# Layer-1 attention: prompt and cache scores contracted over 80 rows instead of 64

### What does this kernel compute?

```
s_loc = einsum('bqhd,bikhd->bhqik', qr, kb) * scale + bias      # 8 rows of the window
s_ctx = einsum('bqhd,blhd->bhql', qr, k_ctx) * scale            # 512 cached tokens
p = softmax(concatenate([s_loc, s_ctx], axis=-1))
out = einsum(p_loc, vb) + einsum(p_ctx, v_ctx)
```

### What was edited?

"p" and "c" units contract over partitions 0 to 79 as "l" units do. The sums stay the same because at least one side of each product is zero on partitions 64 to 79: `pen` and `qoh` get 512 leading columns of zeros for the prompt, and GpSimd clears both key buffers of the cache, `Kc`, once. The transfers of `pen` and `qoh` now count on the semaphore of the cache keys and are awaited ahead of the first unit of pairs 0 and 1 (before, all four heads' together ahead of unit 2 of pair 0).

```diff
-    d_pen = din("pen", [16, 1472])
-    d_qoh = din("qoh", [16, 1024])
+    d_pen = din("pen", [16, 1984])
+    d_qoh = din("qoh", [16, 1536])
...
                     if i == 0:
                         eng.wait_ge(l_ev.sem, l_ev.at(c, "k", 0))
                         eng.wait_ge(l_ev.sem, l_ev.at(c, "q", 0))
+                        if c < 2:
+                            eng.wait_ge(kc_in[c].sem, kc_in[c].at(*((1,) if c else ("pen", 1, 1))))
                     if i == 1:
                         eng.wait_ge(l_ev.sem, l_ev.at(c, "q", 1))
                         eng.wait_ge(kc_in[c % 2].sem, kc_in[c % 2].at(c))
+                        if c == 0:
+                            eng.wait_ge(l_set.sem, l_set.at("c"))
...
                     if i == 2:
                         eng.wait_ge(l_ev.sem, l_ev.at(c, "k", 2))
-                        if c == 0:
-                            eng.wait_ge(pen_in.sem, pen_in.at(3, 1))
...
-                            t = mm(out[:, (2 * s + cc) * 256:(2 * s + cc + 1) * 256], K[0:64, k0:k0 + 128], Q[0:64, s * 256:(s + 1) * 256], True, True)
+                            t = mm(out[:, (2 * s + cc) * 256:(2 * s + cc + 1) * 256], K[0:80, k0:k0 + 128], Q[0:80, s * 256:(s + 1) * 256], True, True)
                 elif kind == "c":
                     for a in range(2):
                         t_ = 2 * n + a
-                        t = mm(out[:, a * 512:(a + 1) * 512], Kc[c % 2][0:64, hh, t_ * 128:(t_ + 1) * 128], Q[0:64, 512 + qb * 512:1024 + qb * 512], True, True)
+                        t = mm(out[:, a * 512:(a + 1) * 512], Kc[c % 2][0:80, hh, t_ * 128:(t_ + 1) * 128], Q[0:80, 512 + qb * 512:1024 + qb * 512], True, True)
...
+            for k in Kc:
+                eng.memset(k, 0.0)
             for v in Vc:
                 t = eng.memset(v[:, :, 64:128], 1.0)
             t.then_inc(l_set.sem, l_set.up("c"))
+            eng.wait_ge(l_set.sem, l_set.at("c"))
             cache(0)
...
-                eng.dma_start(out=KTL[i // 2][i % 2][64:80, 512:1984], in_=d_pen).then_inc(pen_in.sem, pen_in.up(i, 0))
-                eng.dma_start(out=QTL[i // 2][i % 2][64:80, 512:1536], in_=d_qoh).then_inc(pen_in.sem, pen_in.up(i, 1))
+                eng.dma_start(out=KTL[i // 2][i % 2][64:80, :], in_=d_pen).then_inc(kc_in[i // 2].sem, kc_in[i // 2].up("pen", i, 0))
+                eng.dma_start(out=QTL[i // 2][i % 2][64:80, :], in_=d_qoh).then_inc(kc_in[i // 2].sem, kc_in[i // 2].up("pen", i, 1))
```

More of the change, by code:

```diff
@@ L421, in emit @@
         dn_st, dn_ld = sig("dn_st", 16), sig("dn_ld", 16)
-        l_set, pen_in, x_sp = sig("l_set"), sig("pen_in", 16), sig("x_sp", 16)
+        l_set, x_sp = sig("l_set"), sig("x_sp", 16)
         l_p, l_sq, l_ss, l_ln, l_rs, l_ev = sig("l_p"), sig("l_sq"), sig("l_ss"), sig("l_ln"), sig("l_rs"), sig("l_ev")
@@ L3179, in _prep_inputs @@
                 pen[i, kr_ - r0] = 0.0
-        m["pen"] = np.ascontiguousarray(np.concatenate([np.repeat(pen[:, 4 * t:min(4 * t + 4, 23)], 32, axis=1) for t in range(6) for _ in range(2)],
+        m["pen"] = np.ascontiguousarray(np.concatenate([np.zeros((16, 512), f32)] + [np.repeat(pen[:, 4 * t:min(4 * t + 4, 23)], 32, axis=1) for t in range(6) for _ in range(2)],
                                                        axis=1))
-        m["qoh"] = np.ascontiguousarray(np.repeat(np.eye(16, dtype=f32), 64, axis=1))
+        m["qoh"] = np.concatenate([np.zeros((16, 512), f32), np.repeat(np.eye(16, dtype=f32), 64, axis=1)], axis=1)
         m["cache_k1T"] = np.ascontiguousarray(g["cache_l1_na_k"][b].transpose(2, 1, 0).reshape(64, 16 * 512))
```

### What did one profiled run look like?

The page is one execution under the profiler, slowest core; times in us unless marked ns, Lnnn a source line. Parts: engine busy times, 40 slices in busy tenths (PEclk is TensorE's granted clock), DMA queues, the critical chain, the costliest instruction groups (busy, mean ns, idle before and its releaser), DMA issues.

```text
span 1899.0 us, 30977 instructions; the slowest of 8 cores (1892.2 to 1899.0 us)
## 1 busy us (share of the span) xinstructions
PE 1792.3 (94%) x9573; PEld 856.8 (45%) x9748; DVE 1123.2 (59%) x1792; ACT 1059.6 (56%) x1434; POOL 367.9 (19%) x343
## 2 busy tenths in 40 slices
PE   1998899999999999999999999999999889999999
PEld 0444434444444444444444444555554434444444
DVE  1466654545343236566666646688888775665754
ACT  4455589999999965511112125688888753111121
POOL 3313444525244113000000112300110030000000
PEclk9999989999999999999999999999999999999999
DMA  9952142257557693533334422732342613223413
GB/s 191 174 91 50 31 97 64 64 115 147 104 112 131 99 214 73 130 76 82 78 87 97 77 67 78 134 71 55 68 87 53 170 24 62 45 45 53 72 32 133
DMA packets 117084, 172.49 MB, mean 91 GB/s; under 512 B 17079, under 2 KB 73783, under 8 KB 115390
## 3 DMA queue, kind: packets, MB, share of 16 engines
q0 software_dynamic: 72224, 82.38, 28.3%
q1 hardware_dynamic: 44702, 88.12, 15.0%
HBM read 227.53 MB, written 25.31 MB: 133 GB/s over the span
## 4 chain that ended last, share of the span: by engine, by line
PE 86%; DVE 4%; issue 4%; ACT 3%; DMA 3%; POOL 0%; DVEq 0%; ACTq 0%; SPq 0%; POOLq 0%
PE psum L774 86%; DMA w<-w_ada 2%; ACT PT L2179 1%; DMA x<-scr_x 1%; DVE PL L1633 0%; DVE x L1630 0%; ACT sstat L2179 0%; DVE KTL L1630 0%; DVE tmp_m L1630 0%; DVE pooled L1742 0%; DVE ssk L1709 0%; DVE w L1630 0%; POOL sq_m L2580 0%; ACT rden L2179 0%; ACT E L2179 0%
## 5 line engine op out<-in xcount | busy, mean ns | idle before, releaser
L774 PE MATMUL psum<-h_mlp,w 128*128 128x512 bf16 (+1 forms) x2205 | 488.8, 376 | 5.4 <-DVE KTL L1630 2.4
L2179 ACT ACTIVATE PT<-psum 128x1024 bf16<-128x1024 f32 (+1 forms) x440 | 415.4, 987 | 31.3 <-PE psum L774 19.3
L2179 ACT ACTIVATE relu<-psum 128x512 f32<-128x512 f32 (+1 forms) x224 | 131.3, 588 | 521.9 <-PE psum L774 516.4
L774 PE MATMUL psum<-act,w 128*128 128x512 bf16 (+1 forms) x1761 | 380.1, 375 | 1.6
L774 PEld LDWEIGHTS psum<-h_mlp,w 128*128 128x128 bf16 x2240 | 216.8, 98 | 258.7 <-issue 17.1
L1633 DVE TENSOR_TENSOR act<-relu 128x512 bf16<-128x512 f32 (+1 forms) x224 | 154.0, 690 | 225.3 <-ACT relu L2179 225.3
L774 PEld LDWEIGHTS psum<-act,w 128*128 128x128 bf16 x1792 | 175.4, 98 | 204.6
L774 PE MATMUL psum<-QT,KT 96*128 96x512 bf16 (+2 forms) x896 | 255.1, 367 | 7.9 <-ACT PT L2179 1.4
L774 PE MATMUL psum<-PT,Vh 128*128 128x512 bf16 (+2 forms) x855 | 246.6, 366 | 2.9 <-ACT PT L2179 0.6
L1630 DVE SCALAR_TENSOR_TENSOR xT<-psum,mods,xT 128x512 f32<-128x512 f32 (+1 forms) x256 | 186.7, 733 | 54.0 <-PE psum L774 35.7
L1630 DVE SCALAR_TENSOR_TENSOR x<-psum,mods,x 128x512 f32<-128x512 f32 x200 | 147.9, 749 | 46.5 <-PE psum L774 29.5
(11 more groups left out here) (196 smaller groups left out, 2082.3 us busy)
## 6 DMA issues: line engine op xcount, KB each, us to landing
w<-w_mlp POOLq DMA_DIRECT2D x32, 1024.0 KB, 10.9
w<-w_ada POOLq DMA_DIRECT2D x24, 1024.0 KB, 10.8
x_b<-xall POOLq DMA_DIRECT2D x9, 1024.0 KB, 17.0
RA<-scr_k SPq DMA_DIRECT2D x40, 192.0 KB, 3.6
Tst<-rbt SPq DMA_DIRECT2D x16, 480.0 KB, 4.0
scr_t<-Tst SPq DMA_DIRECT2D x16, 480.0 KB, 4.9
T<-scr_t SPq DMA_DIRECT2D x16, 480.0 KB, 4.0
xT<-xall SPq DMA_DIRECT2D x3, 2048.0 KB, 23.7
```

The lines of the kernel that those rows point to most:

```text
L774: return eng.matmul(out, lhsT=lhsT, rhs=rhs, start=start, stop=stop)
L2179: return eng.activation(out=out, in_=in_, func=func, scale=scale)
```

### What were the times without the change?

| what | before |
|---|---|
| span of core 2; of all cores | 1899.0 us; 1892.2 to 1899.0 us |
| busy over the span: PE, DVE, ACT, POOL | 94%, 59%, 56%, 19% |
| chain that ended last, share of PE | 86% |
| first layer-1 score matmul of core 2 | at 1214.70 us |
| `pen` for the first head, issued by GpSimd | at 1192.94 us, 4.3 to 6.4 us to landing |
| busy in 1440 to 1480 us (of 40 us): PE, ACT, DVE | 36.20, 37.28, 32.30 us |
| granted clock, 1240 to 1480 us; 1560 to 1600 us | 1.00; 0.91 |

### What was expected?

TensorE was taken to set the pace in layer 1's attention. Of 16 us saved there, 14 remain without the last pair and waits for ScalarE eat 2, so 1899 - 12 = 1887 us, between 1883 and 1893.

### Faster or slower?

New time over old: 0.9967, so close to no change.

The changed kernel takes 1893.12 us (median of 7 runs, 1891.26 to 1895.86) against 1899.06 us (median of 5, 1898.20 to 1900.09); the ratio is 0.9967, with a 95% interval of 0.9957 to 0.9977, so it is about 6.3 us faster. Executions in which the cores of one die were granted a lower clock, and which took up to some 300 us longer for it, are left out of every time here. The profiled execution took 1891.26 us, and its slowest core, core 2 again, spans 1889.7 us at a mean granted clock of 0.992 (0.991 before).

The account below looks back on a forecast made before the run.

Parts of the forecast that it names:

- each change between 64 and 128 partitions costs TensorE about 0.1 us: Layer 1 attention: each switch to or from 64 partitions loses 0.09 to 0.10 us, 16 us over 80 units.
- The idle time ahead of the weight loads: Layer 1: idle before 64-partition weight loads, 22.2 and 7.2 us, taken as agreeing with the cost of partition changes.
- the change adds no columns, and the clearing of `Kc` and the longer transfers cost nothing: Start of layer 1: no added columns; delayed work issued at 1192.94 us, needed at 1214.70, should cost nothing.
- the last pair gives nothing because ScalarE keeps the pace (2 of the 16 us): At 1440 to 1480 us ScalarE is busy 37.28 of 40 us, leaving 14 us from seven pairs.
- waits for ScalarE eat another 2 us of the seven pairs: In layer 1's seven pairs, each 2 us shorter, ScalarE is about 95% busy; its waits take 2 us.
- The way to the slower side, a lower clock: Denser stretch of some 260 us granted clock 0.91, adding about 25 us, ending near 1908 us; slower had chance 0.03.

### Why was the prediction right in direction and too large in size?

**The main cause.** The kernel became about 6.3 us faster and not 12. Making the 64-partition score matmuls 80 partitions high takes 1.92 us a pair of heads off TensorE (the layer has eight such pairs), and only 0.72 us reach a pair's length, because VectorE first and ScalarE behind it cannot follow and TensorE waits for them. The number that shows it: with both engines lightened by about 3 us of work a pair in the kernel before and in the changed one, the same change is worth 1.86 us a pair; with VectorE alone lightened 1.43, with ScalarE alone 1.00.

**That each change between 64 and 128 partitions costs TensorE about 0.1 us: right.** In a steady pair of the kernel before, the 20 such starts come 1.92 us late in sum, 0.096 us each; after the change there are none, and a cache unit of 1,024 columns goes from 0.53 to 0.43 us. The 160 changes of the layer come to 15.4 us, where the prediction had 16. The idle time ahead of the weight loads, which it took as agreeing, is weaker evidence: ahead of the cache loads it fell only from 22.2 to 12.2 us. The Trainium skill, TensorEngine Tiling (Array Packing), section Key Properties, says that a change of the tiling mode drains TensorE. That a matmul over 64 partitions stands in another mode than one over 80 or 128 no run here shows; the 0.096 us a change would fit it.

**That the change adds no columns, and the clearing of `Kc` and the longer transfers cost nothing: right.** The columns of a pair are 34.69 us in both kernels. Clearing and its wait put off the issue of `pen` by 2.7 us against GpSimd's other work, which still leaves it 19 us ahead of the first score.

**That the last pair gives nothing because ScalarE keeps the pace (2 of the 16 us): nearly right in size, but read at the wrong place.** The stretch from 1440 to 1480 us, which the prediction took for the last pair, is mostly the seventh; the eighth starts at 1482.48 us before and at 1474.18 after. The seventh and the eighth pair of the kernel after, core 2 (length, busy PE, PEld, DVE, ACT, POOL, then granted clock, DMA share, GB/s):

```profile
1438.10:1474.18 36.08, 31.98 (x193) 17.23 (x192) 30.06 (x62) 33.84 (x49) 2.87 (x4) 1.00 0.19 42
1474.18:1504.60 30.42, 26.88 (x155) 14.11 (x154) 23.31 (x50) 23.18 (x30) 1.67 (x2) 0.94 0.70 224
```

In the seventh pair ScalarE is busy 33.84 of 36.08 us, and TensorE's longest waits there are for its exponentials, 2.4 us in two waits; this pair gives 0.5 us (36.59 to 36.08). The eighth pair gives 0.4 us up to its last local scores (30.8 to 30.4): little, as forecast. But ScalarE is busy for only 23.18 of 30.42 us there, no more than VectorE, so it is not full, though TensorE waits 3.2 us for its exponentials. What holds the eighth pair back stays open.

**That waits for ScalarE eat another 2 us of the seven pairs: this is the step that failed,** the term of the sum "I let waits for it eat another 2 us". Of some 13.4 us that left TensorE in the first seven pairs (about 140 changes of 0.096 us), the stretch shrank by 5.4 us; 8 us went back into waits, four times the allowance. The engine was wrong too: in the first six pairs it was VectorE more than ScalarE. I ranked the two by their busy share over 40 us, 35.90 us for ScalarE and 33.85 for VectorE, and took a share of 95% as room for nearly all of the gain. Yet TensorE, ScalarE and VectorE hand work to each other in a fixed order with one or two buffers between them, and what counts is whether an eviction is done when the matmul that needs its bank comes up. VectorE's evictions of `QTL` and `Vb` held up the next matmul by 0.35 and 0.71 us from start to start (0.40 us before for the second), in a pair where VectorE was busy for only 33.43 of 37.97 us. The Trainium skill, TensorEngine Tiling (Array Packing), section PSUM Bottleneck, warns that after a 4x speedup of TensorE by tiling the copies out of PSUM may become the limit. Here it showed after TensorE's work of a pair had shrunk by 5%: with VectorE's copies out of PSUM made shorter, 1.43 us a pair came through in place of 0.72.

**The sum.** 1899 - 12 = 1887 us was forecast and 1893.12 us measured, at the upper edge of the stated 1883 to 1893 and about half of the forecast gain. On core 2 seven pairs give 5.4 us and the last 0.4; the timed ratio says 6.3 with an interval of 4.4 to 8.2 us.

**The way to the slower side, a lower clock, did not occur:** the granted clock of core 2 is 1.00 from 1240 to 1480 us in both kernels, and 0.94 in the eighth pair of both.

### What carries over to other kernels?

In this kernel a short run of matmuls over 64 partitions between runs over 128 cost TensorE about 0.1 us on the way in and as much on the way out; making them 80 partitions high with zero rows cost no time on TensorE and saved both. Heights between 64 and 80 were not tried. Before you book such a gain, look at the engines that hand buffers back to TensorE: an engine that was 88% busy was already late at single places here, and part of each freed microsecond turned into a wait there. An experiment that lightens the followers in both kernels shows how much of a gain is only held back by them.

### What did the runs show that was not expected?

Taking 3 us of work a pair from ScalarE or VectorE, or from both, moved the pairs of the kernel before by 0.04 to 0.25 us only, and those of the changed kernel by 0.31, 0.91 and 1.38 us. In the steady pairs the slack in the followers was nearly used up by a change that shortened TensorE's work by 5%. And the engine with the smaller busy share (VectorE, 33.43 us against 33.87 in the third pair) held back three times as much as the one with the larger (0.91 against 0.31 us a pair). The two cuts differ in kind, though: VectorE's shortened copies out of PSUM, ScalarE's only exponentials in place, so this ranks these pieces of work and not the engines in general.

The whole time moved more than the steady pairs: with both cuts alone the kernel before took 0.9967 of its time (0.9956 to 0.9979), about 6 us less. On core 1 1.7 us of that lie in the seventh pair, which went from 36.6 to 34.9 us.
